# Eleven weight slabs cast into their slots in block 0, not in DRAM during the opening

**Trace summary.** The page is one execution under the profiler, slowest core; times in us unless marked ns, Lnnn a source line. Parts: engine busy times, 40 slices in busy tenths (PEclk is TensorE's granted clock), DMA queues, the critical chain, the costliest instruction groups (busy, mean ns, idle before and its releaser), DMA issues.

```text
span 1142.4 us, 18752 instructions; the slowest of 8 cores (1135.7 to 1142.4 us)
## 1 busy us (share of the span) xinstructions
PE 998.1 (87%) x6016; PEld 485.7 (43%) x6016; DVE 657.3 (58%) x988; ACT 526.1 (46%) x755; POOL 149.8 (13%) x278
## 2 busy tenths in 40 slices
PE   1717749998987988999999999999999999999995
PEld 1314224463442444446444444446434444554442
DVE  6588774633778446665587456745684463422136
ACT  3446544245545645226766453246665342321124
POOL 7110222120110121011000210000000110100011
PEclk9856859999999999999999999999999999999998
DMA  9997699999996553977895747936444549454431
GB/s 199 192 185 149 92 133 233 220 206 221 200 174 158 178 184 87 282 223 160 220 235 148 243 139 195 294 98 217 147 120 121 180 160 296 148 184 148 130 102 74
DMA packets 75839, 202.07 MB, mean 177 GB/s; under 512 B 24416, under 2 KB 26592, under 8 KB 75744
## 3 DMA queue, kind: packets, MB, share of 16 engines
q1 hardware_dynamic: 63216, 159.21, 43.6%
q0 software_dynamic: 11952, 40.80, 24.4%
q10 hardware_dynamic: 576, 0.85, 0.4%
HBM read 203.62 MB, written 43.78 MB: 217 GB/s over the span
## 4 chain that ended last, share of the span: by engine, by line
PE 64%; DVE 11%; issue 11%; ACT 10%; DMA 2%; POOL 1%; DVEq 0%; ACTq 0%; SPq 0%; POOLq 0%
PE ps L854 34%; PE ps L1036 6%; PE ps L1046 6%; PE ps L1074 4%; PE ps L1009 4%; PE ps L1021 3%; DVE lcx L1440 3%; PE ps L861 2%; ACT L1088 2%; DMA x_res<-x 2%; PE ps L1058 1%; ACT hm L1088 1%; ACT hm L1178 1%; DVE hid L1576 1%; ACT L1173 1%
## 5 line engine op out<-in xcount | busy, mean ns | idle before, releaser
L854 PE MATMUL ps<-h,slot 128*128 128x512 bf16 x1216 | 273.8, 383 | 0.2
L854 PE MATMUL ps<-hm,slot 128*128 128x512 bf16 x896 | 221.5, 398 | 7.6 <-ACT hm L1088 3.9
L854 PEld LDWEIGHTS ps<-h,slot 128*128 128x128 bf16 x1216 | 119.0, 99 | 145.6 <-issue 8.1
L1576 DVE TENSOR_TENSOR hid<-ftmp,ps 128x512 bf16<-128x512 f32 x88 | 59.4, 684 | 153.1 <-ACT ftmp L1088 90.1
L854 PEld LDWEIGHTS ps<-hm,slot 128*128 128x128 bf16 x896 | 90.0, 102 | 122.4 <-issue 28.3
L1088 ACT ACTIVATE hid<-ps,hcol 128x512 f32<-128x512 f32 x58 | 39.6, 686 | 116.7 <-PE ps L854 116.6
L1036 PE MATMUL ps<-slot,hid 128*128 128x512 bf16 x384 | 87.2, 383 | 3.9 <-DVE hid L1576 2.2
L1088 ACT ACTIVATE ftmp<-ps 128x512 f32<-128x512 f32 x88 | 51.4, 596 | 66.0 <-PE ps L854 53.4
L1440 DVE SCALAR_TENSOR_TENSOR lcx<-a2r,colp_sb,lcx 128x512 f32<-128x512 bf16 (+1 forms) x96 | 72.1, 751 | 10.7 <-DVE lcx L1437 0.5
L753 POOL DMA_DIRECT2D slot<-wall x64 | 35.9, 564 | 284.1 <-PE ps L854 211.1
L1046 PE MATMUL ps<-slot,hid 128*128 128x512 bf16 x320 | 72.0, 379 | 0.0
(11 more groups left out here) (205 smaller groups left out, 1386.4 us busy)
## 6 DMA issues: line engine op xcount, KB each, us to landing
slot<-w_bf SPq DMA_DIRECT2D x185, 512.0 KB, 5.2
slot<-wall POOLq DMA_DIRECT2D x63, 512.0 KB, 14.4
w_bf<-slot SPq DMA_DIRECT2D x52, 512.0 KB, 10.5
x_res<-x SPq DMA_DIRECT2D x16, 512.0 KB, 11.5
out<-x_res SPq DMA_DIRECT2D x15, 512.0 KB, 10.0
w_bf<-wall POOLq DMA_DIRECT2D x11, 512.0 KB, 20.9
stmp<-x SPq DMA_DIRECT2D x10, 512.0 KB, 5.8
gB<-gains SPq DMA_DIRECT2D x8, 512.0 KB, 11.9
```

What stands on the lines that cost most here:

```text
L854: mm = e.matmul(bank, lhsT=w[:, c0 + k * step:c0 + k * step + 128], rhs=rhs(k), start=(k == 0), stop=(k == kt - 1))
L1576: e.tensor_tensor(out=blk(hid, i), in0=F(i % 2), in1=bank_of(("fu", b, i)), op=ALU.mult).then_inc(drained_by(("fu", b, i)), 1)
```

**Starting point.**

| what | value |
| --- | --- |
| time, median of 3 | 1142.43 us (1141.58 to 1144.43) |
| time of the profiled execution | 1143.97 us |
| its span on the slowest core | 1142.4 us |
| busy: TensorE, VectorE, ScalarE, GpSimd | 87%, 58%, 46%, 13% |
| chain that ended last | TensorE 64%, VectorE 11%, issue 11%, ScalarE 10%, DMA 2% |
| transfer engines' busy share, 140 to 180 us | 1.00 to 1.02 |
| the same, 360 to 380 us and 420 to 440 us | 0.36 and 0.23 |
| the eleven casts in DRAM | issued from 36.9 to 154.1 us, median 20.9 us to landing |

**Reference program.**

```python
h = rms_norm(x, g_mix)
z = h @ w_in + b_in                      # 512 + 1024 + 2 * 1024 columns
y_a = s5_mixer(z[..., :512], ...)        # diagonal complex scan, gelu, GLU
y_b = rglru_mixer(z[..., 512:1536], ...) # conv of 4 taps, gated linear recurrence
merged = sigmoid(z_ga) * (y_a @ w_a_out) + sigmoid(z_gb) * (y_b @ w_b_out)
x = x + merged @ w_o
h2 = rms_norm(x, g_ffn)
x = x + (silu(h2 @ w_ffn_gate) * (h2 @ w_ffn_up)) @ w_ffn_down   # hidden 2816
gate_p = sigmoid(rms_norm(x, g_ple_gate) @ w_ple_gate + b_ple_gate)
x = x + gate_p * rms_norm(p @ w_ple, g_ple)
return rms_norm(x, g_final)
```

**Patch.** The list of the eleven slabs becomes empty. The casts in DRAM are no longer issued; in block 0 the eleven slabs are cast from `wall` into their slots by GpSimd's queue, at most four steps after the slot's last use or one step before the slab's use, and written back to `w_bf` by SyncE's queue. Their fetches in blocks 1 to 3 wait for that write-back, as those of the other slabs do.

```diff
-AHEAD = tuple(range(E_DN + 6, E_DN + 12)) + (E_PL,) + tuple(range(E_PG, E_PG + 4))
+AHEAD = ()
@@
                 elif b == 0 and (kind in ("ri", "k6") or kind == "sym" and i == 0):
-                    entry = AHEAD[i if kind == "ri" else 8 + i if kind == "k6" else 10]
-                    e.dma_start(out=wb_d[entry][:, 0:SLOT], in_=wall_d[entry]).then_inc(dahead, 16)
+                    for entry in AHEAD[i if kind == "ri" else 8 + i if kind == "k6" else 10:][:1]:
+                        e.dma_start(out=wb_d[entry][:, 0:SLOT], in_=wall_d[entry]).then_inc(dahead, 16)
```

**Effect.** Slower: a run takes 0.78% more time than it did.

| | before | after |
| --- | --- | --- |
| time, median | 1142.79 us | 1152.22 us |
| ratio, 95% interval | | 1.0078 (1.0058 to 1.0098) |
| span of the slowest core in the profiled execution | 1142.4 us | 1151.4 us |

The kernel became slower by 9.4 us. Where the time went is read by cutting each core's timeline at three marks: the first matmul of the down projection's first token tile in a block, the first matmul of the gate, and the gate's last one. The table has medians of the eight cores, in microseconds (a median of each column, so the columns need not add up).

A forecast was written before the change was run, and what follows sets the result against it. The prediction took ScalarE and VectorE, not slabs, to bound TensorE in the opening. A likeliest gate stall of 2.5 us minus 1 us of opening gain gave +1.5 us: 1144 us, range 1138 to 1150.

The forecast's parts named there:

- The opening gives only about 1 us, for nothing on the path waits for what is freed: Opening, 37 to 154 us: eleven casts leave GpSimd's queue; gain 1 us, through GpSimd's casts that wait behind issues.
- A cast costs 3.4 us of all engines and there is room for eleven: Block 0: eleven 512 KB casts at about 3.4 us add some 37 us to a stretch with room.
- Most slabs have 18 us or more from free slot to use, so they don't matter: Block 0: most slabs' slots come free 18 us or more before use; the last two gate slabs' do not.
- The last two gate casts land late and stall TensorE by 0 to 5 us, 2.5 as the likeliest: Block 0's gate: slots free at 410.6 us, first use 424.96, casts landing about 421 and 424.5; stall 0 to 5.
- Two roots stand ahead of the last casts: Block 0's gate: the last two casts stand behind two root computations, the second ending at 415.8 us.

**Why the prediction was wrong.**

The main cause of the slowdown of 9.4 us (1142.79 to 1152.22 us, where +1.5 us had been forecast) is the write-backs of the seven down-projection and embedding slabs, which the change adds to block 0's second half. With all eleven casts left in place and only these seven write-backs taken out of block 0, its down projection and gate took 42.9 and 25.5 us, as in the kernel before (42.9 and 25.4), where the changed kernel took 48.0 and 30.8. They cost in two ways. First, a slot cannot be refilled before its write-back has landed, and the queue that wants to refill it stands there in order: on the slowest core GpSimd idled 8.43 us before a gate cast with the roots behind it, and TensorE waited 6.0 us, not 2.1, for the normalisation that needs a root. Putting the same seven write-backs early, with the same bytes, brought the down projection from 48.0 to 43.6 us. Second, beside the write-backs the last gate casts land late: in 17.6 to 18.6 us on the four cores that issued them earliest, where TensorE waited 5.4 to 8.6 us for the gate's casts. Issued at the same point, the last cast landed in 14.27 us with early write-backs and in 9.61 us without them, both on core 0, and the gate stayed at 29.2 us with them.

Point by point:

- *The opening gives only about 1 us, for nothing on the path waits for what is freed.* The reason was right, and even the 1 us cannot be seen: the waits of TensorE from 130 to 200 us are 11.9 and 7.7 us after, 11.8 and 7.7 before, and the down projection of block 0 begins at 375.8 us on the median core, 376.5 before, where the cores of one execution lie between 371 and 380. That the casts were out of the way is plain from the engines' busy share, 0.15 and no longer 1.02 from 140 to 160 us. (The engines were not full in all of the stretch from 37 to 154 us, as the prediction has it: their share was 0.37 from 100 to 120 us.)
- *A cast costs 3.4 us of all engines and there is room for eleven.* The price was right (3.6 us by the rows after). The room was not counted right: the sum stands against a stretch of 120 us, but the casts, the write-backs, the x loads and the fetches meet between 385 and 430 us, where the share was 0.95 to 1.04 on the slowest core.
- *Most slabs have 18 us or more from free slot to use, so they don't matter.* This is the step that failed. The casts of those slabs, the seven, were indeed in time, for TensorE waited for none of them; what they brought with them was not priced. The slab that is cast is also written back, and the slot that it leaves is free only when that write has landed. The prediction took the write-backs as mere traffic beside the casts, and the waits of the refill on them, which stand in the kernel's text, were left out. With only these seven slabs changed, and the gate slabs cast ahead, the kernel still took 1150.96 us against 1144.86 (ratio 1.0049, 1.0034 to 1.0064): on the slowest core SyncE's queue stood 17.5 us at write-backs and TensorE 5.4 us for the gate's fetches. With these seven write-backs also placed four steps behind their cast it took 1145.86 against 1145.91 (ratio 0.9998, 0.9985 to 1.0011).
- *The last two gate casts land late and stall TensorE by 0 to 5 us, 2.5 as the likeliest.* TensorE did wait for these casts, but not for the reason given, that their slots come free late. With only the four gate slabs changed the kernel was at 1144.87 us against 1144.86 and the gate at 25.4 us. They stall TensorE by more than 0.6 us only beside the other seven. The term was also mis-sized: 5.1 us to landing had been read where the engines were half empty, and in the full stretch the last casts took 15.1 to 18.6 us by core; TensorE's waits for gate casts came to 1.7 to 8.6 us.
- *Two roots stand ahead of the last casts.* True, and with little price: GpSimd computes each in under a microsecond. On the slowest core what stood ahead of them was the wait for a write-back; on the four cores that issued the last casts earliest, these stood within about 1 us of their place in the run without the seven write-backs, and only their landing was late.
- A term that was missing altogether: TensorE's clock. Of 6.6 us by which the down projection grew on the slowest core, 2.3 are 23 matmuls behind the wait of 6.0 us that took 7.46 and not 5.13 us, at a granted clock of 0.50 from 418 to 422 us. The wait alone does not fix this: on one core of the kernel before, the same 23 matmuls took 6.81 us behind a wait of 2.14 us, on another 5.13.

The Trainium skill bears on both ways. Its page "DMA: Bandwidth & Descriptors" says in the section "Anatomy of one DMA — SWDGE (gpsimd) path" that the transfer engines do not wait on semaphores, and that any such wait is served by the issuing engine ahead of the dispatch. The trace agrees: 8.43 us of idle GpSimd stand in front of a cast, and the roots ran directly behind it. The same page of the Trainium skill says in "Queues, rings and completion order" that an engine takes packets of the queue rows that have work in turns. That GpSimd's last cast landed later beside SyncE's transfers, in 14.27 us against 9.61, is in keeping with it, though no run here shows the turns themselves.

What stays open is by which transfers the last cast is held to 14.27 us. With early write-backs both these and the next block's x loads run beside it, for SyncE stood at three write-backs until their casts had landed and issued the x loads 32.4 us behind the down projection's mark, not 24.0; no run took the two apart. The full share alone does not decide it, for with the write-backs early and the gate slabs fetched the share was 0.98 to 1.00 from 400 to 420 us on one core, and TensorE waited for no transfer there.

**What to carry to other kernels.**

A write-back of a buffer is part of the buffer's occupation: when a load is replaced by a cast with a write-back, add the write's landing to the time until the buffer can be filled again, and look at which in-order queue will stand at that wait and what small work is behind it. Place the write soon after the data has landed, not shortly before its last use, and look at what stands behind it in its own queue, which waits until the load has landed (10.6 us of SyncE on core 0 with early write-backs). Read transfer room in the ten or twenty microseconds in which the transfers meet, and take landing times from a stretch that is as full as the one to come.

**What the runs showed of the hardware.**

- A write-back of 512 KB from a slot landed in 6.2 us (median, 340 to 460 us before) and in 14.3 us (383 to 432 us after, engines full); a cast in 5.1 and in 11.7 us. A fetch of the bf16 copy rose less, from 4.8 to 7.2 us.
- After TensorE had stood idle its granted clock could stand at the lower level for a while: on the slowest core four gate matmuls took 1.87 us directly behind a wait of 2.27 us (granted clock 0.50), where four take 1.02 at the higher level. It was not so behind every wait: with early write-backs four took 1.02 us behind a wait of 3.49 us on core 0 (granted clock 1.00).
